# Staging 64 modulation chunks in ten places of a fused convolution and attention kernel, and respreading the products over the blocks

### What is the reference?

```python
def modulation(c, w, b, n):
    m = jax.nn.silu(c) @ w + b
    return jnp.split(m, n, axis=-1)

def modulated_norm(x, g, shift, scale):
    return rmsnorm(x, g) * (1.0 + scale[:, None, :]) + shift[:, None, :]

def short_conv_layer(x, c, mod_w, mod_b, norm_g, w_in, conv_w, w_out):
    shift, scale, gate = modulation(c, mod_w, mod_b, 3)
    h = modulated_norm(x, norm_g, shift, scale)
    proj = h @ w_in
    b_gate, c_gate, u, z = jnp.split(proj, 4, axis=-1)
    y = b_gate * causal_dwconv(c_gate * u, conv_w)
    y = y * jax.nn.silu(z)
    return x + gate[:, None, :] * (y @ w_out)

# main
x = short_conv_layer(x, ...)
kv_shift, kv_scale = modulation(c, kv_mod_w, kv_mod_b, 2)
k, v = split(modulated_norm(x, kv_norm_g, kv_shift, kv_scale) @ w_kv)
shift, scale, gate = modulation(c, b_mod_w, b_mod_b, 3)
q, z = split(modulated_norm(x, b_norm_g, shift, scale) @ w_qz)
x = x + gate * ((stick_breaking_attention(q, k, v) * silu(z)) @ w_out)
out = rmsnorm(x, final_norm_g)
```

### What does the change do?

The chunks are staged in ten places instead of six: the first 30 chunks go round the old six, the next 22 go round two places in xn tile 0 (6, 7) and two in xn tile 3 (4, 5), and the last twelve use 8, 9 (xn tile 1), once more 6, 7, and 8, 9 again; before, chunks from the 36th on had two places. A load into places 6 to 9 waits until the blocks of that tile are through. The 48 late products stand in blocks 8 to 25 without 11, 14 and 21, two to four in a block, instead of 8 to 21. The output products of tiles 0 and 2 stand in three blocks (3, 3, 2) instead of four (2 each), those of tile 0 from block 11 on instead of 10. The third tile's x is asked for behind the eight gate chunks (at the 24th chunk instead of the 21st); its norm stays in block 14. The output weights are asked for in GpSimd's block 6 instead of 3. The fourth tile's x is loaded from block 14 on instead of 13, its squares stand in block 18 instead of 19 and its norm in 21 instead of 22, waiting for the last product in places 4 and 5 instead of for all 64. The preparation of the second layer's first weights begins in block 28 instead of 29, and its folds are spread over blocks 29 to 31 instead of 30 and 31.

```diff
--- before.py
+++ after.py
@@ -15,7 +15,10 @@
 TT = 512
 NTT = S // TT
 EPS = 1e-6
-NSTG, XSTG = 6, 36
+STAGES = [i % 6 for i in range(30)] + [(6, 7, 4, 5)[i % 4] for i in range(22)] + [8, 9, 6, 7] + [8, 9] * 4
+NSTG = 10
+LAST_IN = {b: max(i for i in range(64) if STAGES[i] == b) for b in range(NSTG)}
+XIN_AFTER = max(i for i in range(30) if STAGES[i] < 4) + 1
 RING = 4096
 ARENA = 52336
 NX, NL, NZG = 6, 5, 8
@@ -27,15 +30,17 @@
 CHUNKS = list(range(8, 16)) + list(range(0, 8)) + list(range(16, 64))
 
 
-REDUCES = {8: 4, 9: 4, 10: 4, 11: 4, 12: 4, 13: 3, 15: 3, 16: 3, 17: 4, 18: 4, 19: 4, 20: 4, 21: 3}
-OUTS = {8 * tt + k0 + i: (tt, 2 * i, 2 * i + 2) for tt, k0 in ((0, 10), (1, 9), (2, 9)) for i in range(4)}
+REDUCES = {8: 2, 9: 3, 10: 3, 12: 4, 13: 4, 15: 3, 16: 3, 17: 4, 18: 4, 19: 4, 20: 3, 22: 3, 23: 3, 24: 3, 25: 2}
+OUTS = {11: (0, 0, 3), 12: (0, 3, 6), 13: (0, 6, 8), 25: (2, 0, 3), 26: (2, 3, 6), 27: (2, 6, 8)}
+OUTS.update({17 + i: (1, 2 * i, 2 * i + 2) for i in range(4)})
 
 
 NORMS = [(0, 0), (1, 0), (2, 0), (3, 0), (0, 1), (1, 1), (2, 1), (3, 1)]
-SQUARES = {1: 3, 2: 11, 3: 19, 4: 22, 5: 25, 6: 29}
+SQUARES = {1: 3, 2: 11, 3: 18, 4: 22, 5: 25, 6: 29}
 
 LOADS = {0: (3, 4), 1: (5,), 2: (6, 7)}
-NORMALIZE = {6: 1, 14: 2, 22: 3}
+WO_LOAD = 6
+NORMALIZE = {6: 1, 14: 2, 21: 3}
 POOL_NORMALIZE = {25: (4, 0, 3), 26: (4, 3, 6), 27: (4, 6, 8), 28: (5, 0, 3), 29: (5, 3, 6), 30: (5, 6, 8)}
 
 
@@ -349,14 +354,16 @@
         WO = lambda k: wo[:, k] if k < 2 else woX[:, k - 2]
 
 
-        buf_of = lambda i: i % NSTG if i < XSTG else 4 + i % 2
+        buf_of = lambda i: STAGES[i]
+        freed_at = lambda i: max([i2 + 1 for i2 in range(i) if buf_of(i2) == buf_of(i)], default=0)
         nth_of = [sum(buf_of(i2) == buf_of(i) for i2 in range(i + 1)) for i in range(64)]
 
         def stage(i):
             b = buf_of(i)
             if b < 4:
                 return xT[:, 2 * b:2 * b + 2, 3 * TT:]
-            return xn[:, 3, 4 * (b - 4):4 * (b - 3), :].rearrange("p a b -> p (a b)").bitcast(F32).rearrange("p (a b) -> p a b", a=2)
+            tt, b = (3, 0, 1)[(b - 4) // 2], b % 2
+            return xn[:, tt, 4 * b:4 * (b + 1), :].rearrange("p a b -> p (a b)").bitcast(F32).rearrange("p (a b) -> p a b", a=2)
 
         def WOB(k):
 
@@ -447,17 +454,17 @@
             w.wait_ge(s_m[buf_of(7)], 16 * nth_of[7])
             load(wA_d, 2, WCH(2), s_w[2])
             for k in range(32):
-                if 13 <= k < 17:
-
-                    w.wait_ge(s_red, XSTG)
-                    c = 2 * (k - 13)
+                if 14 <= k < 18:
+
+                    w.wait_ge(s_red, XIN_AFTER)
+                    c = 2 * (k - 14)
                     e.dma_start(out=xT[:, c:c + 2, tl(3)], in_=xT_d[:, c:c + 2, tl(3)]).then_inc(s_x[3], 16)
                 w.wait_ge(s_sz, k + 1)
                 w.wait_ge(s_bs, k + 1)
                 e.tensor_tensor(out=szb[:, k % 2, :], in0=szb[:, k % 2, :], in1=bsb, op=ALU.mult).then_inc(s_gate, 1)
                 for j in LOADS.get(k, ()):
                     load(wA_d, j, WCH(j), s_w[j])
-                if k == 3:
+                if k == WO_LOAD:
                     for j in range(8):
                         e.dma_start(out=WO(j), in_=wAo_d[j]).then_inc(s_wo[j], 16)
                 if k in POOL_NORMALIZE:
@@ -466,6 +473,7 @@
                     w.wait_ge(s_rst, no + 1)
                     w.wait_ge(s_g[3], 8 * (tt + 1))
                     w.wait_ge(s_xa, 8 * (tt + 1))
+                    w.wait_ge(s_red, 1 + LAST_IN[7 if tt == 0 else 9])
                     for c in range(c0, c1):
                         e.tensor_tensor(out=xn[:, tt, c, :], in0=xT[:, c, tl(tt)], in1=rstd[:, no % 2, :], op=ALU.mult).then_inc(s_nP, 1)
                 if k in (25, 26):
@@ -518,14 +526,12 @@
                 if i == 16:
                     x_in(1)
                     w.wait_ge(s_w[6], 32)
-                elif i == 21:
+                elif i == 24:
                     x_in(2)
-                if XSTG <= i < XSTG + 2:
-                    w.wait_ge(s_red, XSTG)
-                elif i >= XSTG:
-                    w.wait_ge(s_red, i - 1)
-                elif i >= NSTG:
-                    w.wait_ge(s_red, i - NSTG + 1)
+                if freed_at(i) > 0:
+                    w.wait_ge(s_red, freed_at(i))
+                elif buf_of(i) >= 6:
+                    w.wait_ge(s_g[3], 8 if buf_of(i) < 8 else 16)
                 e.dma_start(out=stage(i), in_=modT_d[CHUNKS[i]].rearrange("p (a b) -> p a b", a=2)).then_inc(s_m[buf_of(i)], 16)
             for s in range(-5, n + 2):
                 for t, i in plan.first[s] + plan.early[s] + plan.second[s] + plan.main[s]:
@@ -661,7 +667,7 @@
                         stats(sums[gi][0], [sums[gi][1]], sq)
                 if k == 0:
                     prep_a(0)
-                if k == 29:
+                if k == 28:
 
                     part(plan.front_prep[:1])
                 elif k == 31:
@@ -991,6 +997,7 @@
                         finish_norm(t.tt, {2: (0, 1, 2), 3: (3, 4, 5), 4: (6, 7)}[i])
 
             def add_b(src, tt, jo):
+                w.wait_ge(s_mod, 5)
                 e.scalar_tensor_tensor(out=xT[:, jo, tl(tt)], in0=src, scalar=mod[:, 56 + jo:57 + jo], in1=xT[:, jo, tl(tt)],
                                        op0=ALU.mult, op1=ALU.add).then_inc(s_xb, 1)
 
@@ -1024,7 +1031,7 @@
                         add_a(OUTS[k][0], adds.pop(0))
                     if norm:
                         if NORMALIZE[k] == 3:
-                            w.wait_ge(s_red, 64)
+                            w.wait_ge(s_red, 1 + LAST_IN[5])
                         normalize_a(NORMALIZE[k], norm[:3])
                         del norm[:3]
                     reduce_mod((more + 1) // 2 if last else more // 2)
@@ -1032,10 +1039,8 @@
                 if tt == 0:
                     w.wait_ge(s_prepA, j + 1)
                     e.tensor_copy(out=bias4[:, j, :], in_=ps[:, 6, 0:4]).then_inc(s_b4, 1)
-                if k == 30:
-                    part(plan.front_prep[1:6])
-                elif k == 31:
-                    part(plan.front_prep[6:10])
+                if k >= 29:
+                    part(plan.front_prep[1 + 3 * (k - 29):4 + 3 * (k - 29)])
                 w.wait_ge(s_csb, k + 1)
                 w.wait_ge(s_g[1], k + 1)
                 w.wait_ge(s_b4, j + 1)
@@ -1064,10 +1069,12 @@
                 if k >= NY:
                     w.wait_ge(s_oA, 8 * ((k - NY) // 8 + 1))
                 e.tensor_tensor(out=yj[:, k % NY, :], in0=acc[:, r, :], in1=szb[:, r, :], op=ALU.mult).then_inc(s_y, 1)
-                if k == 9:
+                if k == 10:
                     add_bias(2, 3)
-                elif k == 22:
-                    add_bias(3, 8)
+                elif k == 25:
+                    add_bias(7, 8)
+                elif k == 23:
+                    add_bias(3, 7)
                     w.wait_ge(s_mod, 4)
                     gmod(GMKV, 32, 1)
                     gmod(GMB, 48, 2)
```

### What does the profiler show before the change?

One profiled execution on the slowest core, in us unless ns is written; L12 is line 12 of the kernel. 1 busy time (PEld: TensorE's weight loads), 2 busy tenths in 40 slices (PEclk: granted clock), 3 DMA queues, 4 the chain that ended last, 5 costly groups with the idle time before them and its releaser, 6 DMA issues.

```text
span 1127.4 us, 19272 instructions; the slowest of 8 cores (1119.2 to 1127.4 us)
## 1 busy us (share of the span) xinstructions
PE 966.5 (86%) x6112; PEld 410.3 (36%) x6112; DVE 902.6 (80%) x1531; ACT 778.7 (69%) x935; POOL 99.7 (9%) x111
## 2 busy tenths in 40 slices
PE   0379979899899878888998989989989999888886
PEld 0035434344344434423433433434334344332222
DVE  0653778888656555999999999999999999978786
ACT  0225424325545326999999999999999999976793
POOL 0024102111165000000000000000000000000000
PEclk9689989989999989989999999999999999998898
DMA  8979973564040012020002010020020020103114
GB/s 209 230 186 177 231 220 113 179 195 149 1 76 1 1 19 38 1 38 1 1 1 38 2 33 7 1 38 1 2 38 1 1 38 1 20 1 76 38 38 149
DMA packets 27490, 73.13 MB, mean 65 GB/s; under 512 B 2176, under 2 KB 2176, under 8 KB 27392
## 3 DMA queue, kind: packets, MB, share of 16 engines
q1 hardware_dynamic: 19904, 48.83, 14.5%
q0 software_dynamic: 7488, 23.07, 12.2%
HBM read 84.47 MB, written 8.39 MB: 82 GB/s over the span
## 4 chain that ended last, share of the span: by engine, by line
PE 53%; ACT 14%; DVE 13%; issue 11%; DMA 7%; SPq 1%; DVEq 0%; ACTq 0%
PE ps L655 12%; PE ps L617 9%; PE ps L562 5%; PE ps L696 5%; PE ps L705 4%; PE ps L568 4%; ACT scratch_sb L877 4%; DMA xT_sb<-modT 4%; PE ps L723 4%; ACT scratch_sb L862 4%; PE ps L684 4%; DMA xn_sb<-modT 3%; PE ps L626 3%; PE ps L729 2%; ACT scratch_sb L867 2%
## 5 line engine op out<-in xcount | busy, mean ns | idle before, releaser
L877 ACT ACTIVATE scratch_sb<-ps 128x2048 bf16<-128x2048 f32 (+1 forms) x160 | 275.2, 1720 | 37.8 <-PE ps L729 19.5
L617 PE MATMUL ps<-xn_sb,wch_sb 128*128 128x512 bf16 x768 | 185.0, 385 | 24.1 <-DVE scratch_sb L980 9.1
L1105 DVE TENSOR_TENSOR scratch_sb<-scratch_sb 128x2048 bf16<-128x2048 bf16 (+1 forms) x160 | 177.6, 1110 | 4.0 <-ACT scratch_sb L862 3.7
L655 PE MATMUL ps<-xn_sb,scratch_sb 128*128 128x512 bf16 x768 | 176.5, 380 | 0.0
L862 ACT ACTIVATE scratch_sb<-ps 128x1024 bf16<-128x1024 f32 (+1 forms) x160 | 152.3, 952 | 19.1 <-PE ps L705 18.2
L867 ACT ACTIVATE scratch_sb<-scratch_sb 128x1024 bf16<-128x1024 bf16 (+1 forms) x160 | 158.5, 991 | 0.0
L1089 DVE TENSOR_SCALAR scratch_sb<-scratch_sb 128x2048 bf16<-128x2048 bf16 (+1 forms) x160 | 101.4, 634 | 29.4 <-ACT scratch_sb L877 29.1
L617 PEld LDWEIGHTS ps<-xn_sb,wch_sb 128*128 128x128 bf16 x768 | 73.8, 99 | 119.6 <-issue 41.5
L723 PE MATMUL ps<-scratch_sb 64*128 64x512 bf16 (+1 forms) x640 | 91.6, 364 | 21.0 <-ACT scratch_sb L877 21.0
L655 PEld LDWEIGHTS ps<-xn_sb,scratch_sb 128*128 128x128 bf16 x768 | 74.8, 98 | 89.3 <-issue 2.0
L1111 DVE TENSOR_TENSOR scratch_sb<-scratch_sb 128x1024 bf16<-128x1024 bf16 (+1 forms) x160 | 100.6, 629 | 0.3
(11 more groups left out here) (92 smaller groups left out, 1168.1 us busy)
## 6 DMA issues: line engine op xcount, KB each, us to landing
xn_sb<-modT SPq DMA_DIRECT2D x40, 512.0 KB, 4.6
xT_sb<-modT SPq DMA_DIRECT2D x24, 512.0 KB, 13.8
wch_sb<-wB POOLq DMA_DIRECT2D x16, 512.0 KB, 6.8
xT_sb<-xT SPq DMA_DIRECT2D x3, 2048.0 KB, 27.0
scratch_sb<-wA POOLq DMA_DIRECT2D x12, 512.0 KB, 13.0
outT<-xT_sb SPq DMA_DIRECT2D x3, 2048.0 KB, 9.8
wch_sb<-wA POOLq DMA_DIRECT2D x4, 512.0 KB, 12.2
xT_sb<-xT POOLq DMA_DIRECT2D x4, 512.0 KB, 5.8
```

What stands on the lines that cost most here:

```text
L617: m = e.matmul(bank(t), lhsT=wch[:, buf, kc, g * 128:(g + 1) * 128], rhs=xn[:, t.tt, kc, :], start=(kc == 0), stop=(kc == 7))
L655: i = e.matmul(ps[:, (4 * k + gi) % 6, :], lhsT=WCH(j)[:, kc, g * 128:(g + 1) * 128], rhs=xn[:, tt, kc, :], start=(kc == 0), stop=(kc == 7))
L877: e.activation(out=Xb[:, u % NX, :, :, c0:TT].rearrange("p a b c -> p (a b) c"), in_=ps[:, 0:4, c0:TT], func=AF.Exp, scale=0.125).then_inc ...
L1105: e.tensor_tensor(out=Xs, in0=Xs, in1=Pb[:, s % 2, None, :, c0s:TT].to_broadcast([128, 2, 2, TT - c0s]), op=ALU.mult).then_inc(s_A, 1)
```

### How long did it take before?

| | before |
|---|---|
| time, median of 3 runs | 1130.06 us (1128.65 to 1184.15) |
| profiled execution, its own time | 1128.94 us |
| its span | 1127.4 us |
| spans of the 8 cores | 1119.2 to 1127.4 us |
| PE busy | 966.5 us, 86% |
| DVE busy | 902.6 us, 80% |
| ACT busy | 778.7 us, 69% |
| POOL busy | 99.7 us, 9% |
| chain that ended last | PE 53%, ACT 14%, DVE 13%, issue 11%, DMA 7% |

### Did it help?

Change in run time: -1.0%.

The changed kernel takes 1117.8 us (median, 1115.09 to 1118.8) against 1129.36 us measured beside it; the ratio is 0.9899, 95% interval 0.9882 to 0.9917. That is 11.5 us off, 1.0%. The forecast was 1115 us, 15 us off. Some executions of either kernel fall in a slower state (1184.15 us is one of the kernel before), so all ratios here are of the undisturbed ones.

The account below looks back on a forecast made before the run. TensorE was taken to set the pace (6.9 us a full block) except for four holes; gains of 6.6 + 2.5, 6.5 + 2, 2 to 3 and about 1, less 4, net about 16 us: 1115 us, range 1107 to 1128.

Parts of the forecast that it names:

- The first hole: TensorE idle 6.6 us in 140 to 160 us; forecast to close, also returning 2.5 us of lowered clock.
- The reason for it: Eight products ahead of the gate's bias, not twelve behind the third tile's x: 4.9 us VectorE work, 3.8 us wait go.
- The second hole: TensorE idle 6.5 us in 220 to 240 us; four late stages remove 9.5 us of transfer, gaining 6.5 + 2 us.
- The third hole: TensorE idle 4.0 us in 280 to 300 us, from products crowding ahead of the norm; should halve, 2 to 3 us.
- The charge of 4 us: Cost in blocks of three products: about 6.8 us of VectorE beside 6.9 of TensorE, nothing spare for waits, and block 21.
- The folds over three blocks: Second layer's weight folds, now spread over three blocks; claimed to gain about 1 us.
- All of it reaches the end: Net about 16 us, all ahead of a chain continuing through TensorE, so claimed to show in the final time.
- The strongest other way: Late out weights and third tile's x stall ScalarE's squares after block 11; new hole 15 to 20 us, 1135 us.

### Why was the forecast right, and where it was too high?

The forecast was that two holes of TensorE in the convolution blocks (the first ahead of the first tile's output products, the second ahead of the second tile's) close and a third halves, about 16 us net, 1115 us; measured were 11.5 us, 1117.8 us. The direction, the place and the two main mechanisms held; the third did not, and the sizes were read on one core. How far the changed kernel leads the kernel before, block by block, shows which terms were off. Blocks are counted 0 to 31, and the lead is the mean of eight cores at VectorE's last step of a block unless TensorE is named.

The main cause of the gain is in two parts, and each was taken away by itself. In blocks 6 to 13, 6.75 us are gained, and the table of products makes them: with the old table put back alone this stretch loses 7.3 us instead, with the old load order besides 2.5 us. The old table puts twelve products into blocks 8 to 10, the new one eight, and the first output products wait behind them, for the work and for the chunks. In blocks 13 to 20, 7.03 us are gained, and the number of places makes them: with two late places in turn and all else changed, the stretch gains 0.09 us, VectorE waits 12.9 us for chunks between 200 and 300 us on core 3 instead of 0.5, and the kernel takes 1127.59 us, ratio 0.9978 to the kernel before. With four places and the old table and load order it takes 1130.83 us, ratio 1.0012. So with either part put back the change gains 0.2% at most; with both in place 1.0%. By the ratios the places are worth 0.8% and the table 1.3 to 1.5%, each beside the other. If the two add up, the rest of the change costs a little over 1%; that is arithmetic, as the kernel with both parts put back was not run. Candidates are the output products squeezed into three blocks and the norm moved to block 21.

Point by point:

- *The first hole, 6.6 us and 2.5 us of lowered clock, closes.* It closed (TensorE 19.57 of 20 us busy at a clock of 1.00), but the term was too large: 9.1 us forecast, 6.75 measured, 5.8 on TensorE itself. It was read on core 3, where the hole was 6.59 us deep; on the eight cores it was 3.70 to 7.83, mean 5.25. The clock was read there too: granted in 140 to 160 us were 0.83 on three cores, 0.91 on four and 1.00 on one. A hole that differs by a factor of two between cores that run the same program is not worth what one core shows.
- *The reason for it: eight products ahead of the gate's bias instead of twelve behind the third tile's x.* The number of products was the reason. The place of x in the queue was not: with the output weights and the third tile's x asked for as early as before, the kernel took 1116.82 us, ratio 0.9878. Under the old table the place of x does count: 1135.32 us with the late load, 1130.83 with the early one.
- *The second hole, 6.5 us and 2 us of clock, vanishes with four late stages.* The mechanism was right and the size too high: 8.5 us forecast, 5.7 measured on TensorE (7.03 at VectorE's marks, part of which is VectorE catching up). The hole went from 6.29 to 2.36 us, the same on every core. What stays is VectorE's own work on the cores where it can be told: with the late products halved it is gone on four cores of eight, and on the other four a wait for a chunk takes its place.
- *The third hole halves, 2 to 3 us, as products no longer crowd ahead of the norm.* This is the step that failed. The hole is 3.92 us before and 3.20 after, 0.7 us less. Products make the smaller part of it: with the late ones halved in the kernel before, 2.52 us stay, so they account for 1.4 us. For the rest TensorE waits for ScalarE's squares, and a piece of 1.8 us of that kind stands in the changed kernel with whole and with halved products alike. The other piece, 1.1 to 2.0 us, now waits for an add; products stand behind the norm, three each in blocks 22 to 24.
- *The charge of 4 us, since blocks of three products leave VectorE nothing to spare.* The reason was rightly seen: halving the products of the changed kernel gave 4 us back (1114.55 us, ratio 0.9859). But the stretches measured above already hold this cost, so the terms were too high beyond it: they came to 20.6 to 21.6 us ahead of the charge and 16.6 to 17.6 behind it (the forecast rounded that to 16 and took off 15), against 11.8 measured.
- *The folds over three blocks, about 1 us.* Blocks 24 to 31 gained 0.30 us, 0.9 on TensorE. The folds were not put back by themselves, and TensorE has two new waits for squares in these last blocks, 1.31 and 0.85 us on core 3, which the kernel before has not.
- *All of it reaches the end.* So it did: 11.78 us at block 31, 11.5 us in the timed runs.
- *The strongest other way, 1135 us, by loads that come too late.* It did not happen, but it was near. With only the table of products put back, the 25th chunk, which is asked for behind the third tile's x, is wanted two blocks earlier; VectorE waits 8.4 us for it on core 3, TensorE's hole is 12.8 us, and the kernel takes 1135.32 us.

How tight VectorE is shows in its timeline in blocks 15 and 16 of the changed kernel, core 3 (L904 is the product; L1051, L1057, L1064 and L1071 are the block's own steps; L464 is GpSimd's multiply):

```profile
201.68 0.74 DVE L1057 SCALAR_TENSOR_TENSOR scratch_sb<-scratch_sb,vecs_sb 128x512 f32<-128x512 f32 x1
202.25 1.29 POOL L464 TENSOR_TENSOR scratch_sb<-scratch_sb 128x512 f32<-128x512 f32 x1 [6.07 <-ACT scratch_sb L820]
202.52 1.57 DVE L1064 SCALAR_TENSOR_TENSOR scratch_sb<-scratch_sb,vecs_sb 128x512 f32<-128x512 f32 x1
...
206.30 0.68 DVE L1071 TENSOR_TENSOR scratch_sb<-scratch_sb 128x512 bf16<-128x512 f32 x1
206.91 0.74 DVE L1051 SCALAR_TENSOR_TENSOR scratch_sb<-ps,scratch_sb 128x512 f32<-128x512 f32 x1
207.57 1.21 DVE L904 SCALAR_TENSOR_TENSOR xn_sb<-xn_sb,scratch_sb 128x1024 f32<-128x1024 f32 x1
...
208.72 0.75 DVE L1057 SCALAR_TENSOR_TENSOR scratch_sb<-scratch_sb,vecs_sb 128x512 f32<-128x512 f32 x1
209.29 1.30 POOL L464 TENSOR_TENSOR scratch_sb<-scratch_sb 128x512 f32<-128x512 f32 x1 [5.04 <-ACT scratch_sb L820]
209.58 1.56 DVE L1064 SCALAR_TENSOR_TENSOR scratch_sb<-scratch_sb,vecs_sb 128x512 f32<-128x512 f32 x1
```

From one L1057 to the next are 7.04 us with no wait in between, where TensorE needs 6.9. The forecast had 6.8 us for such a block from the usual durations. It left out the 0.8 us between a L1064 of 0.73 us and one of 1.57, when GpSimd's multiply runs; some of that comes back, as each instruction starts some 0.07 us before the end of the one ahead. A norm of eight instructions in the block before puts VectorE behind, and at 7.04 us a block against 6.9 it doesn't catch up until the output products give TensorE more to do.

What stays open: whether the rest of the change costs that 1%, and how it is shared between the squeezed output products, the earlier norm and the folds. None was put back alone, and neither part of the main cause was put alone into the kernel before.

### What carries over to other kernels?

Count the places of a staging ring against the time from issue to landing, not against the bandwidth: waits of 1 to 2 us that never stand out in a list add up to a hole when the consumer is near its limit (with two places in turn, 13 waits, 12.9 us). Then look whether the consumer can use what arrives: more places under a crowded schedule, or a better schedule over too few places, gained 0.2% at most here, the two together 1.0%. Price a hole by all cores of the profile; a depth that varies from core to core belongs in the sum with its mean. And measure a lead on the engine that sets the pace: at VectorE's marks blocks 20 to 24 seemed to lose 1.75 us where TensorE gained 0.75.

### What did the runs show of the hardware?

An instruction of VectorE with both inputs in SBUF that meets a running multiply of GpSimd takes as long as GpSimd needs to finish, and then most of its own time. In the changed kernel, core 3, a product of 1.21 us took 2.15 us:

```profile
219.55 1.23 DVE L904 SCALAR_TENSOR_TENSOR xn_sb<-xn_sb,scratch_sb 128x1024 f32<-128x1024 f32 x1
220.11 1.79 POOL L464 TENSOR_TENSOR scratch_sb<-scratch_sb 128x512 f32<-128x512 f32 x1 [8.82 <-ACT scratch_sb L820]
...
220.84 2.15 DVE L904 SCALAR_TENSOR_TENSOR xn_sb<-xn_sb,scratch_sb 128x1024 f32<-128x1024 f32 x1
```

GpSimd ends at 221.90 us and the product at 222.99, 1.09 us later, nearly its whole duration alone. In blocks 15 to 17 it happens once a block, at a cost of 0.8 to 0.9 us of VectorE. The Trainium skill, page "SBUF — State Buffer", section "Who interferes with whom", says that a VectorE instruction with two SBUF inputs contends with a GpSimd instruction that reads SBUF, that the shared ports are an exclusive lock, and that issue order decides who blocks. The trace agrees: the multiply that began under the first product took 1.79 us instead of 1.3, and the second product waited for the multiply.

The same program on eight cores had, in the kernel before, its first hole 3.70 to 7.83 us deep in one execution and the second 5.68 to 7.12 us, where VectorE waited for chunks ahead of them on most cores, while the 2.36 us left of the second in the changed kernel were 2.35 to 2.37 us on every core.
